# Mixture-of-experts layer: routing weights in the PSUM copy, and gathers that add into the residual

## The chip, the cores and the metric

The kernel runs on one NeuronCore of a Trainium2 chip. The metric is the device time of one execution in microseconds (us); lower is better. In the rows TensorE is called PE, VectorE DVE, ScalarE ACT, GpSimd POOL and SyncE SP.

## The reference

One inference step of a one-layer encoder: a token mixer (attention and a recurrent branch), then a mixture of experts, then a final norm. There are 512 prompt tokens and 128 sample tokens of 1024 numbers, 640 in all, in fp32. Only the part behind the token mixer matters here:

```python
def _hier_moe(xn, lp):
    ...
    top_v, top_i = lax.top_k(e_in, TOP_K_IN_GROUP)
    w_sel = jax.nn.softmax(top_v, axis=-1) * g_w
    e_ids = g_sel[:, None] * EXPERTS_PER_GROUP + top_i
    combine = jnp.sum(jax.nn.one_hot(e_ids, N_EXPERTS, dtype=f32) * w_sel[..., None], axis=1)
    y = jnp.zeros((n, D_MODEL), f32)
    for e in range(N_EXPERTS):
        h = jax.nn.silu(xt @ lp['w1'][e]) * (xt @ lp['w3'][e])
        y = y + combine[:, e:e + 1] * (h @ lp['w2'][e]).astype(f32)
    return y.astype(xn.dtype).reshape(shp)
...
    x = x + mix
    x = x + _hier_moe(_rmsnorm(x, lp['norm2_g']), lp)
...
    y_prompt = _rmsnorm(xp, final_norm_g)
    y_sample = _rmsnorm(xs, final_norm_g)
```

There are 16 experts with a hidden width of 512. Each token takes part in two of them, and the residual `x` gets the sum of the two outputs, each times its own weight.

## The kernel before

The kernel is one long program of stages with a barrier of all engines between them. On each engine the order of work is the order in which the code is written, and engines wait for one another at semaphores. Up to about 800 us it computes the token mixer, whose output projection leaves the residual of all 640 tokens in SBUF as `x2`, five tiles of 128 tokens by 1024 numbers.

*Routing (about 800 to 817 us).* For every token and each of its two choices (k = 0, 1) DVE works out a row (which block of 64 tokens) and a place in it; `slot` is 64 x row + place. Each of the 16 experts has one block, and further ones as its tokens need them. Ten pairs of one-hot tables, `at_place` (128 tokens x 128) and `at_block` (128 tokens x 38 rows), are multiplied on TensorE (L1491) to turn the lists around: which token stands at which place of which row.

*Experts (822 to 1164 us).* `each_block` runs one step for each block, in order, on every engine. In the step of block b TensorE computes its up-products (L1773, two halves), turns the hidden values of block b-1 (L1781), turns the tokens of block b+1 (`turn_tokens`, L1764) and computes the down-product of block b-1 (L1792). Weights come in three buffers, which SP refills when TensorE is done with an expert. DVE copies the turned tokens (`turned`) and hidden values (`hidden`) and computes the gated product `gg`; right after the first tokens it works out the routing weights `wgt` (L1875 to L1880). ScalarE copies the down-product from PSUM to `yb` and stores it in DRAM, in the rows of its block:

```python
nc.scalar.activation(yb[:, :], DNB[:, :], ACT.Copy).then_inc(y_ready, 1)
```

The place of an output in `yb` is the partition, so the routing weight of a row of `yb` is one number per partition.

*Last stage (1164 to 1195 us).* GpSimd gathers for every tile of 128 tokens the two output rows of each token from DRAM (ten indirect transfers of 128 rows of 4 KB, L1904). DVE multiplies each by its weight and adds it to `x2` (L1923, L1925), ScalarE sums the squares (L1935) and takes the root, DVE scales into `yo` (L1918), and SP stores the tile (L1945).

Of the kernel before, what the change touches and what calls it, by code (L numbers as in the profile page):

```python
# [14 lines left out]
P = 128  # L15
# [1048 lines left out]
def build_rest(nc, A, O, v):  # L1064
# [295 lines left out]
    def load2(eng, e, buf):  # L1360
        eng.dma_start(w2b[buf], w2s[bass.ds(e, 1)].rearrange("o p k n -> p (o k) n")).then_inc(w2_in[buf], 16)

    wo = (on[:, :, :, :].rearrange("p k t c -> p k (t c)"),
          late1[:, :, :, :].rearrange("p k j f -> p (k j) f"))
    st4 = ExitStack()
    g2 = sb("g2", [P, D], ctx=st4)
    xn2 = [sb(f"xn2_{i}", [P, D], ctx=st4) for i in range(2)]
# [20 lines left out]
    rowst = sb("rowst", [P, NE + 1], ctx=st4)  # L1388
    prev = sb("prev", [P, NE + 1], ctx=st4)
    past = sb("past", [P, 2 * TT, MAXOV], ctx=st4)  # L1390
    pr = sb("pr", [P, 5, 2, TT], ctx=st4)
    at_place = sb("at_place", [P, 2 * TT, P], ctx=st4)
    at_block = sb("at_block", [P, 2 * TT, NROWS], ctx=st4)
    r_in, mo_done, x2_ready, wr_ready = sem("r_in"), sem("mo_done"), sem("x2_ready"), sem("wr_ready")
    ss_ready, root4, xn2_ready = sem("ss_ready"), sem("root4"), sem("xn2_ready")
    xn2_stored = [sem(f"xn2_stored{i}") for i in range(2)]
# [267 lines left out]
    hT = sb("hT", [P, 2, P], ctx=st5)  # L1664
    yb = sb("yb", [P, HD], ctx=st5)
    gate = sb("gate", [P, 3], ctx=st5)
    TOKB, UPB, HIDB, DNB = bank[0], bank[2], bank[4], bank[5]

    gf_in, y_stored = sem("gf_in"), sem("y_stored")
    xt_done, xe_ready = sem("xt_done"), sem("xe_ready")  # L1670
# [34 lines left out]
    with nc.Block() as block:  # L1705
# [51 lines left out]
        @block.tensor  # L1757
        def _(pe):
            def turn_tokens(b):
                pe.wait_ge(xg_in, b * 16 + 16)  # L1760
                if not isinstance(b, int) or b > 0:
                    pe.wait_ge(xe_ready, b)
                for c in range(4):
                    mm = nc.tensor.transpose(TOKB[:, c * P:(c + 1) * P], xg[:, c * P:(c + 1) * P], ident)  # L1764
                mm.then_inc(xt_done, 1)

            def up(S, half):
                buf, n = S.up
                pe.wait_ge(w13_in[half][buf], n * UP_ARRIVED[half][buf])
                for c in range(4):  # L1770
                    k = half * 4 + c
                    for j in range(2):
                        mm = nc.tensor.matmul(UPB[j * SLOT:(j + 1) * SLOT, :],  # L1773
                                              xe[:, c, half * SLOT:(half + 1) * SLOT],
                                              up_rows(buf, k, k + 1)[:, 0, :, j * HF:(j + 1) * HF],
                                              start=(k == 0), stop=(k == KT - 1))
                mm.then_inc(up_done[half], 1)

            def turn_hidden():
                for c in range(2):  # L1780
                    mm = nc.tensor.transpose(HIDB[:, c * P:(c + 1) * P], gg[:, c * P:(c + 1) * P], ident)  # L1781
                mm.then_inc(ht_done, 1)

            def down(S):
                buf, n = S.down
                pe.wait_ge(y_ready, S.b)
                pe.wait_ge(ht_ready, S.b)
                pe.wait_ge(w2_in[buf], n * 16)
                for k in range(DNC):
                    j, c = k // 2, k % 2  # L1790
                    for x in range(2):
                        mm = nc.tensor.matmul(DNB[x * SLOT:(x + 1) * SLOT, :], hT[:, c, j * SLOT:(j + 1) * SLOT],  # L1792
                                              w2b[buf][:, k, x * HD:(x + 1) * HD],
                                              start=(k == 0), stop=(k == DNC - 1))
                mm.then_inc(down_done, 1)

            def step(S):
                if S.down is not None:
                    pe.wait_ge(gg_ready, S.b)
                pe.wait_ge(xe_ready, S.b + 1)  # L1800
                up(S, 0)
                if S.down is not None:
                    turn_hidden()
                up(S, 1)
                turn_tokens(S.b + 1)
                if S.down is not None:
                    down(S)

            def last(S):
                pe.wait_ge(gg_ready, S.b)  # L1810
                turn_hidden()
                down(S)

            turn_tokens(0)
            each_block(pe, step, last)

        @block.scalar
        def _(act):
            def outputs(n, d):

                act.wait_ge(y_stored, n * 32 + (CREDIT - 32))
                act.wait_ge(down_done, d + CREDIT)
                nc.scalar.activation(yb[:, :], DNB[:, :], ACT.Copy).then_inc(y_ready, 1)
                act.wait_ge(y_ready, n)
                for x in range(2):
                    act.dma_start(y_d[bass.ds((n - 1) * SLOT, SLOT), x * HD:(x + 1) * HD],
                                  yb[x * SLOT:(x + 1) * SLOT, :]).then_inc(y_stored, 16)

            def step(S):
                if S.down is not None:  # L1830
                    outputs(S.b, S.b - 1)
                act.wait_ge(up_done[1], S.b + 1)
                if S.down is not None:
                    act.wait_ge(s_ready, S.b)
                nc.scalar.activation(th[:, :], UPB[:, 0:HF], ACT.Tanh, scale=0.5).then_inc(th_ready, 1)

            def last(S):
                outputs(S.b, S.b - 1)
                outputs(S.b + 1, S.b)
                act.wait_ge(y_stored, S.b * 32 + (CREDIT + 32))  # L1840
                nc.scalar.activation(gate[:, 2:3], eps_t[:, 0:1], ACT.Copy)

            each_block(act, step, last)

        @block.vector
        def _(dve):
# [15 lines left out]
            def step(S):  # L1862
                if S.down is not None:
                    hidden(S)
                turned(S.b + 1)
                dve.wait_ge(th_ready, S.b + 1)
                nc.vector.scalar_tensor_tensor(gg[:, :], th[:, :], 1.0, UPB[:, 0:HF], ALU.add, ALU.mult) \
                    .then_inc(s_ready, 1)
                dve.wait_ge(s_ready, S.b + 1)
                nc.vector.scalar_tensor_tensor(gg[:, :], gg[:, :], 0.5, UPB[:, HF:FE], ALU.mult, ALU.mult) \  # L1870
                    .then_inc(gg_ready, 1)

            turned(0)
            weigh = Chain(dve, dve_w)
# [3 lines left out]
            weigh(nc.vector.reciprocal(sm[:, :, 13:14], sm[:, :, 12:13]))  # L1878
            weigh(nc.vector.tensor_scalar(wgt[:, 0, :], sm[:, :, 13], 1.0, None, ALU.mult))
            weigh(nc.vector.tensor_tensor(wgt[:, 1, :], sm[:, :, 13], sm[:, :, 9], ALU.mult))  # L1880
            each_block(dve, step, hidden)
    st5.close()
    stw.close()
# [2 lines left out]


    st6 = ExitStack()
    yg = [sb(f"yg{t}", [P, 2, D], ctx=st6) for t in range(TT)]
    sq6 = sb("sq6", [P, D], ctx=st6)  # L1890
    yo = [sb(f"yo{i}", [P, D], ctx=st6) for i in range(2)]
    ss6 = sb("ss6", [P, 3, TT], ctx=st6)
    yg_in = [sem(f"yg_in{t}") for t in range(TT)]
    yo_stored = [sem(f"yo_stored{i}") for i in range(2)]
    x3_ready, sq6_ready, root6, yo_ready, dve6 = sem("x3_ready"), sem("sq6_ready"), sem("root6"), sem("yo_ready"), sem("dve6")
    yp = O["y_prompt"].rearrange("b (t p) d -> p (b t) d", p=P)
    ysm = O["y_sample"].rearrange("b s d -> (b s) d")

    with nc.Block() as block:  # L1899
        @block.gpsimd  # L1900
        def _(pool):
            for t in range(TT):
                for k in range(2):
                    pool.indirect_dma_start(yg[t][:, k, :], None, y_d,  # L1904
                                            bass.IndirectOffsetOnAxis(ap=slot[:, k, t:t + 1], axis=0)) \
                        .then_inc(yg_in[t], 16)

        @block.vector
        def _(dve):
            chain = Chain(dve, dve6)  # L1910
            dve.wait_ge(gf_in, 16)

            def scale_out(t):
                dve.wait_ge(root6, t + 1)
                chain(nc.vector.reciprocal(ss6[:, 2, t:t + 1], ss6[:, 1, t:t + 1]))  # L1915
                if t >= 2:
                    dve.wait_ge(yo_stored[t % 2], 16 * (t // 2))
                nc.vector.scalar_tensor_tensor(yo[t % 2][:, :], x2[:, t, :], ss6[:, 2, t:t + 1], gf[:, :],  # L1918
                                               ALU.mult, ALU.mult).then_inc(yo_ready, 1)

            for t in range(TT):
                dve.wait_ge(yg_in[t], 32)
                chain(nc.vector.scalar_tensor_tensor(x2[:, t, :], yg[t][:, 0, :], wgt[:, 0, t:t + 1],  # L1923
                                                     x2[:, t, :], ALU.mult, ALU.add))
                nc.vector.scalar_tensor_tensor(x2[:, t, :], yg[t][:, 1, :], wgt[:, 1, t:t + 1],  # L1925
                                               x2[:, t, :], ALU.mult, ALU.add).then_inc(x3_ready, 1)
                if t >= 1:
                    scale_out(t - 1)
            scale_out(TT - 1)

        @block.scalar
        def _(act):
            for t in range(TT):
                act.wait_ge(x3_ready, t + 1)
                nc.scalar.activation(sq6[:, :], x2[:, t, :], ACT.Square, accum_out=ss6[:, 0, t:t + 1]) \  # L1935
                    .then_inc(sq6_ready, 1)
                act.wait_ge(sq6_ready, t + 1)
# [37 lines left out]
```

## Time and profile before

| | |
|---|---|
| median of 3 runs (lowest to highest) | 1200.2 us (1199.11 to 1200.98) |
| the profiled execution | 1196.84 us, span 1195.0 us |
| TensorE busy in the span | 1079.9 us |
| VectorE | 497.1 us |
| ScalarE | 268.0 us |
| GpSimd | 411.6 us |

Busy times overlap, and a busy engine is not always the one that sets the time. For a single stage one reads which wait ends last there, who released it, and what the DMA engines did meanwhile. The duration of an instruction in a timeline is its own; the bracket behind it is the time that its engine stood idle before it, with the one that released it.

### The profile page before, as it was taken

The numbers are of one execution on the slowest core, as the hardware profiler recorded it, in microseconds if no ns is written. First come the engines' busy times: TensorE is split into PE (matmuls) and PEld (weight loads), VectorE is DVE, ScalarE is ACT, GpSimd is POOL, SyncE is SP. The second block draws the span as 40 slices with busy tenths as digits, with TensorE's granted clock in tenths as the row PEclk, the third lists the DMA queues.
The fourth block names the chain that finished last, engine by engine and source line by source line (L and its number), as shares of the span: only waits on it lengthen the run. The fifth ranks groups of instructions, "written<-read, shape, count | busy, mean of one in ns | idle before, by whom it ended". The sixth has DMA issues, their size and how long they took to land. (4 is left out here: it accounts for less than half of the span.)

```text
span 1195.0 us, 19600 instructions
## 1 busy us (share of the span) xinstructions
PE 1079.9 (90%) x6868; PEld 779.4 (65%) x6869; DVE 497.1 (42%) x979; ACT 268.0 (22%) x586; POOL 411.6 (34%) x453
## 2 busy tenths in 40 slices
PE   5999999999999985999979999986999999999760
PEld 4888888889888874999979994543333333333220
DVE  4457777786868768300142121233111111111116
ACT  5215334252525334211210001210000000000002
POOL 3666372654738200656646640000110110101003
PEclk9999999999999997999989999996999999999895
DMA  7354334243334201422352218816999573389977
GB/s 232 98 147 128 88 100 116 71 133 92 106 101 128 81 1 36 141 83 75 105 185 70 80 30 314 341 60 250 333 397 397 178 283 123 123 305 398 397 261 263
DMA packets 186539, 204.74 MB, mean 171 GB/s; under 512 B 13607, under 2 KB 132391, under 8 KB 186486
## 3 DMA queue, kind: packets, MB, share of 16 engines
q1 hardware_dynamic: 174790, 177.79, 44.9%
q10 hardware_dynamic: 7936, 13.37, 3.4%
q0 software_dynamic: 3760, 12.85, 3.1%
q8 instruction: 36, 0.59, 0.2%
q14 instruction: 17, 0.14, 0.0%
HBM read 180.84 MB, written 22.95 MB: 171 GB/s over the span
## 5 line engine op out<-in xcount | busy, mean ns | idle before, releaser
L192 POOL TENSOR_TENSOR wh<-raw,zcol 128x256 fp32r<-128x256 f32 x152 | 105.2, 692 | 171.2 <-DMA raw<-in_w_in 162.3
L1773 PE MATMUL bank<-w,xe 128*64 128x512 f32 x576 | 136.1, 617 | 11.3 <-DMA w<-in_w 8.6
L195 POOL TENSOR_TENSOR wl<-raw,wh 128x256 fp32r<-128x256 f32 x152 | 119.1, 783 | 11.9
L512 PE MATMUL bank<-xh,wh 128*128 128x320 f32 x384 | 122.2, 318 | 0.0
L513 PE MATMUL bank<-xl,wh 128*128 128x320 f32 x384 | 118.7, 309 | 0.0
L514 PE MATMUL bank<-xh,wl 128*128 128x320 f32 x384 | 118.6, 309 | 0.0
L1745 POOL TENSOR_TENSOR gate<-gate 128x1 f32<-128x1 f32 x27 | 5.2, 193 | 285.1 <-DVE idx L1849 282.8
L1773 PEld LDWEIGHTS bank<-w,xe 128*64 128x64 f32 x576 | 40.9, 142 | 91.1 <-issue 78.8
L512 PE MATMUL bank<-wh,xh 128*128 128x256 f32 x320 | 93.3, 292 | 1.6 <-POOL wl L195 1.6
L1176 POOL TENSOR_TENSOR w3h<-wraw,zcol 128x1024 fp32r<-128x1024 f32 x32 | 60.9, 1903 | 88.1 <-PE bank L1219 84.4
L513 PE MATMUL bank<-wl,xh 128*128 128x256 f32 x320 | 90.2, 282 | 0.0
L514 PE MATMUL bank<-wh,xl 128*128 128x256 f32 x320 | 90.1, 281 | 0.0
L1217 PE MATMUL bank<-bh,w3h 128*128 128x320 f32 x256 | 80.0, 313 | 6.1 <-DVE bl L1299 6.1
L1180 POOL TENSOR_TENSOR w3l<-wraw,w3h 128x1024 fp32r<-128x1024 f32 x32 | 81.0, 2531 | 2.5
L1860 DVE COPY hT<-bank 128x256 f32<-128x256 f32 x27 | 11.5, 425 | 167.8 <-PE bank L1781 167.8
L1219 PE MATMUL bank<-bh,w3l 128*128 128x320 f32 x256 | 79.7, 311 | 0.0
L1218 PE MATMUL bank<-bl,w3h 128*128 128x320 f32 x256 | 79.7, 311 | 0.0
L1217 PE MATMUL bank<-xh,w3h 128*128 128x320 f32 x256 | 79.1, 309 | 0.0
L512 PEld LDWEIGHTS bank<-xh,wh 128*128 128x128 f32 x384 | 72.1, 188 | 10.5 <-issue 10.5
L1219 PE MATMUL bank<-xh,w3l 128*128 128x320 f32 x256 | 78.9, 308 | 0.0
L1218 PE MATMUL bank<-xl,w3h 128*128 128x320 f32 x256 | 78.9, 308 | 0.0
L513 PEld LDWEIGHTS bank<-xl,wh 128*128 128x128 f32 x384 | 72.2, 188 | 0.2 <-issue 0.2
(275 smaller groups left out, 2083.1 us busy)
## 6 DMA issues: line engine op xcount, KB each, us to landing
w<-in_w SPq DMA_DIRECT2D x44, 1024.0 KB, 15.7
w<-in_w SPq DMA_DIRECT2D x11, 2048.0 KB, 17.8
raw<-in_w_in SPq DMA_DIRECT2D x38, 512.0 KB, 4.8
late<-in_w SPq DMA_DIRECT2D x10, 1024.0 KB, 11.1
on<-in_w SPq DMA_DIRECT2D x5, 2048.0 KB, 15.5
kc<-in_cache_k SPq DMA_DIRECT2D x8, 1024.0 KB, 6.9
vc<-in_cache_v SPq DMA_DIRECT2D x8, 1024.0 KB, 6.0
wraw<-in_w_in SPq DMA_DIRECT2D x16, 512.0 KB, 3.9
```

The source lines that it names most:

```text
L192: nc.gpsimd.tensor_tensor(wh[:, k, j, :], r[:, k, :], zcol[:, 0:1].rearrange("p (a b) -> p a b", a=1) .to_broadcast([P, KT // PIECES, P]), ...
L195: ins = nc.gpsimd.tensor_tensor(wl[:, k, j, :], r[:, k, :], wh[:, k, j, :].bitcast(F32), ALU.subtract)
L512: nc.tensor.matmul(out, ah, bh, start=(k == 0), stop=False)
L513: nc.tensor.matmul(out, ah, bl, start=False, stop=False)
L514: mm = nc.tensor.matmul(out, al, bh, start=False, stop=(k == len(pairs) - 1))
L1176: nc.gpsimd.tensor_tensor(w3h[j][:, :, :], wraw[j][:, :, :], zcol3[:, 0:1].rearrange("p (a b) -> p a b", a=1).to_broadcast([P, KT, P]), AL ...
L1180: nc.gpsimd.tensor_tensor(w3l[j][:, :, :], wraw[j][:, :, :], w3h[j][:, :, :].bitcast(F32), ALU.subtract).then_inc(w3_split, 1)
L1217: nc.tensor.matmul(out, w3h[j][:, k, :], mh[:, k, c], start=(k == 0), stop=False)
L1218: nc.tensor.matmul(out, w3h[j][:, k, :], ml[:, k, c], start=False, stop=False)
L1219: mm = nc.tensor.matmul(out, w3l[j][:, k, :], mh[:, k, c], start=False, stop=(k == KT - 1))
L1773: mm = nc.tensor.matmul(UPB[j * SLOT:(j + 1) * SLOT, :], xe[:, c, half * SLOT:(half + 1) * SLOT], up_rows(buf, k, k + 1)[:, 0, :, j * HF:( ...
L1860: nc.vector.tensor_copy(hT[:, :, :].rearrange("p c q -> p (c q)"), HIDB[:, 0:2 * P]).then_inc(ht_ready, 1)
```

## The change

The tables `at_place` and the row numbers `pr` are kept through the expert stage. DVE fills `at_block` again, this time with the routing weight in the place of the token's number, and TensorE multiplies the ten pairs again, once, in the first step. The result, `wsl`, has for every place (partition) and every row (column) the weight of the token that stands there. ScalarE's copy from PSUM takes its scale from the column of its row, so the stored outputs are weighted already. In the last stage the buffers `yg` and the two additions on DVE are gone: each gather adds its rows into `x2` in the transfer (`compute_op=ALU.add`). All gathers of the first choice come first; a gather of the second choice waits for the first one of the same tile. ScalarE waits for both gathers of a tile instead of for DVE.

```diff
--- before.py
+++ after.py
@@ -1362,6 +1362,11 @@
 
     wo = (on[:, :, :, :].rearrange("p k t c -> p k (t c)"),
           late1[:, :, :, :].rearrange("p k j f -> p (k j) f"))
+    pr = sb("pr", [P, 5, 2, TT], ctx=stw)
+    at_place = sb("at_place", [P, 2 * TT, P], ctx=stw)
+    at_block = sb("at_block", [P, 2 * TT, NROWS], ctx=stw)
+    wsl = sb("wsl", [P, NROWS], ctx=stw)
+    wblk_ready, wsl_done, wsl_ready = sem("wblk_ready"), sem("wsl_done"), sem("wsl_ready")
     st4 = ExitStack()
     g2 = sb("g2", [P, D], ctx=st4)
     xn2 = [sb(f"xn2_{i}", [P, D], ctx=st4) for i in range(2)]
@@ -1388,9 +1393,6 @@
     rowst = sb("rowst", [P, NE + 1], ctx=st4)
     prev = sb("prev", [P, NE + 1], ctx=st4)
     past = sb("past", [P, 2 * TT, MAXOV], ctx=st4)
-    pr = sb("pr", [P, 5, 2, TT], ctx=st4)
-    at_place = sb("at_place", [P, 2 * TT, P], ctx=st4)
-    at_block = sb("at_block", [P, 2 * TT, NROWS], ctx=st4)
     r_in, mo_done, x2_ready, wr_ready = sem("r_in"), sem("mo_done"), sem("x2_ready"), sem("wr_ready")
     ss_ready, root4, xn2_ready = sem("ss_ready"), sem("root4"), sem("xn2_ready")
     xn2_stored = [sem(f"xn2_stored{i}") for i in range(2)]
@@ -1664,7 +1666,7 @@
     hT = sb("hT", [P, 2, P], ctx=st5)
     yb = sb("yb", [P, HD], ctx=st5)
     gate = sb("gate", [P, 3], ctx=st5)
-    TOKB, UPB, HIDB, DNB = bank[0], bank[2], bank[4], bank[5]
+    TOKB, UPB, HIDB, DNB, WSB = bank[0], bank[2], bank[4], bank[5], bank[6]
 
     gf_in, y_stored = sem("gf_in"), sem("y_stored")
     xt_done, xe_ready = sem("xt_done"), sem("xe_ready")
@@ -1803,6 +1805,12 @@
                     turn_hidden()
                 up(S, 1)
                 turn_tokens(S.b + 1)
+                if S.down is None:
+                    for n in range(2 * TT):
+                        pe.wait_ge(wblk_ready, n + 1)
+                        mm = nc.tensor.matmul(WSB[:, 0:NROWS], at_place[:, n, :], at_block[:, n, :],
+                                              start=(n == 0), stop=(n == 2 * TT - 1))
+                    mm.then_inc(wsl_done, 1)
                 if S.down is not None:
                     down(S)
 
@@ -1820,7 +1828,8 @@
 
                 act.wait_ge(y_stored, n * 32 + (CREDIT - 32))
                 act.wait_ge(down_done, d + CREDIT)
-                nc.scalar.activation(yb[:, :], DNB[:, :], ACT.Copy).then_inc(y_ready, 1)
+                act.wait_ge(wsl_ready, 1)
+                nc.scalar.activation(yb[:, :], DNB[:, :], ACT.Copy, scale=wsl[:, bass.ds(n - 1, 1)]).then_inc(y_ready, 1)
                 act.wait_ge(y_ready, n)
                 for x in range(2):
                     act.dma_start(y_d[bass.ds((n - 1) * SLOT, SLOT), x * HD:(x + 1) * HD],
@@ -1869,6 +1878,9 @@
                 dve.wait_ge(s_ready, S.b + 1)
                 nc.vector.scalar_tensor_tensor(gg[:, :], gg[:, :], 0.5, UPB[:, HF:FE], ALU.mult, ALU.mult) \
                     .then_inc(gg_ready, 1)
+                if S.down is None:
+                    dve.wait_ge(wsl_done, 1)
+                    nc.vector.tensor_copy(wsl[:, :], WSB[:, 0:NROWS]).then_inc(wsl_ready, 1)
 
             turned(0)
             weigh = Chain(dve, dve_w)
@@ -1878,6 +1890,10 @@
             weigh(nc.vector.reciprocal(sm[:, :, 13:14], sm[:, :, 12:13]))
             weigh(nc.vector.tensor_scalar(wgt[:, 0, :], sm[:, :, 13], 1.0, None, ALU.mult))
             weigh(nc.vector.tensor_tensor(wgt[:, 1, :], sm[:, :, 13], sm[:, :, 9], ALU.mult))
+            for n in range(2 * TT):
+                k, t = n // TT, n % TT
+                nc.vector.tensor_scalar(at_block[:, n, :], cst[:, K_RAMP:K_RAMP + NROWS], pr[:, 1, k, t:t + 1],
+                                        wgt[:, k, t:t + 1], ALU.is_equal, ALU.mult).then_inc(wblk_ready, 1)
             each_block(dve, step, hidden)
     st5.close()
     stw.close()
@@ -1886,24 +1902,25 @@
 
 
     st6 = ExitStack()
-    yg = [sb(f"yg{t}", [P, 2, D], ctx=st6) for t in range(TT)]
     sq6 = sb("sq6", [P, D], ctx=st6)
     yo = [sb(f"yo{i}", [P, D], ctx=st6) for i in range(2)]
     ss6 = sb("ss6", [P, 3, TT], ctx=st6)
     yg_in = [sem(f"yg_in{t}") for t in range(TT)]
     yo_stored = [sem(f"yo_stored{i}") for i in range(2)]
-    x3_ready, sq6_ready, root6, yo_ready, dve6 = sem("x3_ready"), sem("sq6_ready"), sem("root6"), sem("yo_ready"), sem("dve6")
+    sq6_ready, root6, yo_ready, dve6 = sem("sq6_ready"), sem("root6"), sem("yo_ready"), sem("dve6")
     yp = O["y_prompt"].rearrange("b (t p) d -> p (b t) d", p=P)
     ysm = O["y_sample"].rearrange("b s d -> (b s) d")
 
     with nc.Block() as block:
         @block.gpsimd
         def _(pool):
-            for t in range(TT):
-                for k in range(2):
-                    pool.indirect_dma_start(yg[t][:, k, :], None, y_d,
-                                            bass.IndirectOffsetOnAxis(ap=slot[:, k, t:t + 1], axis=0)) \
-                        .then_inc(yg_in[t], 16)
+            for k in range(2):
+                for t in range(TT):
+                    if k:
+                        pool.wait_ge(yg_in[t], 16)
+                    pool.indirect_dma_start(x2[:, t, :], None, y_d,
+                                            bass.IndirectOffsetOnAxis(ap=slot[:, k, t:t + 1], axis=0),
+                                            compute_op=ALU.add).then_inc(yg_in[t], 16)
 
         @block.vector
         def _(dve):
@@ -1919,19 +1936,12 @@
                                                ALU.mult, ALU.mult).then_inc(yo_ready, 1)
 
             for t in range(TT):
-                dve.wait_ge(yg_in[t], 32)
-                chain(nc.vector.scalar_tensor_tensor(x2[:, t, :], yg[t][:, 0, :], wgt[:, 0, t:t + 1],
-                                                     x2[:, t, :], ALU.mult, ALU.add))
-                nc.vector.scalar_tensor_tensor(x2[:, t, :], yg[t][:, 1, :], wgt[:, 1, t:t + 1],
-                                               x2[:, t, :], ALU.mult, ALU.add).then_inc(x3_ready, 1)
-                if t >= 1:
-                    scale_out(t - 1)
-            scale_out(TT - 1)
+                scale_out(t)
 
         @block.scalar
         def _(act):
             for t in range(TT):
-                act.wait_ge(x3_ready, t + 1)
+                act.wait_ge(yg_in[t], 32)
                 nc.scalar.activation(sq6[:, :], x2[:, t, :], ACT.Square, accum_out=ss6[:, 0, t:t + 1]) \
                     .then_inc(sq6_ready, 1)
                 act.wait_ge(sq6_ready, t + 1)
```

On TensorE, in the first step of the experts, before (the loads fetch the counts of the first expert; `w_0,xe` is the up-product of the next block):

```order
L1764 MATMUL bank<-cst,xg 128x128 x3
L1684 TENSOR_LOAD ovc
L1684 ISA x2
L1692 COMPARE_AND_BRANCH
L1684 TENSOR_LOAD ovp
L1684 ISA x2
L1684 TENSOR_LOAD ovp
L1684 ISA x2
L1693 UNCONDITIONAL_BRANCH
L1693 ISA
L1800 REGISTER_ALU [waits gg_ready]
L1773 MATMUL bank<-w_0,xe 64x512 [waits w13_in00,xe_ready]
```

and now, from the instruction behind that last turn of tokens (`cst,xg`) on:

```order
L1811 MATMUL bank<-at_block,at_place 128x38 [waits wblk_ready] x10
L1686 TENSOR_LOAD ovc
L1686 ISA x2
L1694 COMPARE_AND_BRANCH
L1686 TENSOR_LOAD ovp
L1686 ISA x2
L1686 TENSOR_LOAD ovp
L1686 ISA x2
L1695 UNCONDITIONAL_BRANCH
L1695 ISA
L1802 REGISTER_ALU [waits gg_ready]
L1775 MATMUL bank<-w_0,xe 64x512 [waits w13_in00,xe_ready]
```

The ten products stand between the turn of tokens and the counts; the next up-product still waits for `gg` and comes behind them.

On GpSimd, the end of the expert stage and the last stage, before (`gate` is a one-element step, `slot` holds the row numbers to gather):

```order
L1751 ISA
L1745 TENSOR_TENSOR gate<-gate 128x1 [waits held,xg_in]
L1705 UNCONDITIONAL_BRANCH
L1900 UNCONDITIONAL_BRANCH [waits barrier_Pool_Activation_PE_DVE_SP_gather]
L1904 DMA yg<-block_outputs,slot 128x1024 x10
```

and the same place now:

```order
L1753 ISA
L1747 TENSOR_TENSOR gate<-gate 128x1 [waits held,xg_in]
L1707 UNCONDITIONAL_BRANCH
L1915 UNCONDITIONAL_BRANCH [waits barrier_Pool_Activation_PE_DVE_SP_gather]
L1921 DMA x<-block_outputs,slot 128x1024 x5
L1921 DMA x<-block_outputs,slot 128x1024 [waits yg_in0]
L1921 DMA x<-block_outputs,slot 128x1024 [waits yg_in1]
L1921 DMA x<-block_outputs,slot 128x1024 [waits yg_in2]
L1921 DMA x<-block_outputs,slot 128x1024 [waits yg_in3]
L1921 DMA x<-block_outputs,slot 128x1024 [waits yg_in4]
```

Ten gathers that wait for nothing have become five such and five that each wait for one of the first five, and the destination is `x2` (printed `x`).

On DVE, the beginning of the last stage, before:

```order
L1908 UNCONDITIONAL_BRANCH [waits barrier_Pool_Activation_PE_DVE_SP_release]
L1923 SCALAR_TENSOR_TENSOR x<-yg,wgt,x 128x1024 [waits yg_in0,gf_in]
L1925 SCALAR_TENSOR_TENSOR x<-yg,wgt,x 128x1024 [waits dve6]
L1923 SCALAR_TENSOR_TENSOR x<-yg,wgt,x 128x1024 [waits yg_in1]
L1925 SCALAR_TENSOR_TENSOR x<-yg,wgt,x 128x1024 [waits dve6]
L1915 RECIPROCAL ss<-ss 128x1 [waits root6]
L1918 SCALAR_TENSOR_TENSOR yo<-x,ss,gf 128x1024 [waits dve6]
L1923 SCALAR_TENSOR_TENSOR x<-yg,wgt,x 128x1024 [waits yg_in2]
L1925 SCALAR_TENSOR_TENSOR x<-yg,wgt,x 128x1024 [waits dve6]
```

and the same place now:

```order
L1925 UNCONDITIONAL_BRANCH [waits barrier_Pool_Activation_PE_DVE_SP_release]
L1932 RECIPROCAL ss<-ss 128x1 [waits root6,gf_in]
L1935 SCALAR_TENSOR_TENSOR yo<-x,ss,gf 128x1024 [waits dve6]
L1932 RECIPROCAL ss<-ss 128x1 [waits root6]
L1935 SCALAR_TENSOR_TENSOR yo<-x,ss,gf 128x1024 [waits dve6]
L1932 RECIPROCAL ss<-ss 128x1 [waits root6]
L1935 SCALAR_TENSOR_TENSOR yo<-x,ss,gf 128x1024 [waits yo_stored0,dve6]
```

The two additions of each tile are gone; DVE waits for ScalarE's root (`root6`) from its first instruction on.

## Rows read from the trace of the kernel before

**Rows 1.** The head of the page of the profiled execution.

```profile
span 1195.0 us, 19600 instructions
```

**Rows 2.** TensorE's waits, 820 to 1165 us: in all, times, longest.

```profile
PE bank L1773 <- DMA w<-in_w: 8.6, 5, 4.0
...
PE bank L1773 <- DMA late<-in_w: 3.9, 2, 3.0
```

**Rows 3.** Timeline of TensorE, 800 to 1165 us: start, us, what, idle before.

```profile
799.93 1.93 PE L1461 MATMUL bank<-wr,x2T 128*128 128x20 f32 x16 [0.78 <-ACT x2T L1509]
...
811.78 4.46 PE L1491 MATMUL bank<-at_block,at_place 128*128 128x38 f32 x20 [3.78 <-DVE at_block L1639]
...
834.20 0.66 PE L1764 MATMUL bank<-cst,xg 128*128 128x128 f32 x4
836.75 3.65 PE L1773 MATMUL bank<-w,xe 128*64 128x512 f32 x16 [1.89 <-DVE gg L1870]
...
1095.17 3.65 PE L1773 MATMUL bank<-w,xe 128*64 128x512 f32 x16 [0.15 <-DMA w<-in_w]
```

**Rows 4.** Two stretches: busy us by engine; then TensorE clock, DMA share, GB/s.

```profile
1000.00:1025.00 25.00, 25.00 (x120) 8.24 (x116) 3.85 (x10) 1.96 (x4) 2.31 (x4) 1.00 0.21 51
...
1075.00:1100.00 25.00, 24.85 (x120) 8.54 (x118) 4.39 (x11) 2.35 (x5) 2.31 (x4) 1.00 1.04 399
```

**Rows 5.** The chain that ended last, 1164 to 1195 us, by line.

```profile
by line: DMA yg<-block_outputs,slot 18.2%; DVE yo L1918 16.6%; DVE x L1925 16.0%; DVE x L1923 15.9%; POOL yg L1904 9.1%; issue 6.4%; ACT sq L1935 3.7%; DVE ss L1915 1.6%; ACT ss L1938 1.0%; PEldq L1899 0.1%
```

**Rows 6.** Timeline of the last stage, all engines.

```profile
1164.80 0.96 POOL L1904 DMA_INDIRECT yg<-block_outputs,slot  x1 [8.45 <-PEq L1899]
...
1171.03 1.28 DVE L1923 SCALAR_TENSOR_TENSOR x<-yg,wgt,x 128x1024 f32<-128x1024 f32 x1 [14.95 <-DMA yg<-block_outputs,slot]
...
1174.22 1.28 DVE L1923 SCALAR_TENSOR_TENSOR x<-yg,wgt,x 128x1024 f32<-128x1024 f32 x1 [0.58 <-DMA yg<-block_outputs,slot]
...
1176.62 1.02 POOL L1904 DMA_INDIRECT yg<-block_outputs,slot  x1 [0.30 <-issue]
...
1188.59 1.06 ACT L1935 ACTIVATE sq<-x 128x1024 f32<-128x1024 f32 x1 [2.44 <-DVE x L1925]
...
1190.30 1.28 DVE L1918 SCALAR_TENSOR_TENSOR yo<-x,ss,gf 128x1024 f32<-128x1024 f32 x1
```

**Rows 7.** Four stretches of the last stage, columns as in rows 4.

```profile
1166.00:1168.00 2.00, 0.00 (x0) 0.00 (x0) 0.00 (x0) 0.00 (x0) 1.63 (x2) 0.50 0.67 158
1168.00:1178.00 10.00, 0.00 (x0) 0.00 (x0) 6.28 (x6) 3.87 (x6) 7.50 (x8) 0.50 0.99 373
1178.00:1184.00 6.00, 0.00 (x0) 0.00 (x0) 5.89 (x7) 1.75 (x5) 0.00 (x0) 0.50 0.91 332
...
1191.80:1193.60 1.80, 0.00 (x0) 0.00 (x0) 0.00 (x0) 0.00 (x0) 0.00 (x0) 0.50 0.83 330
```

**Rows 8.** Timeline of DVE, routing and expert stages.

```profile
811.33 0.30 DVE L1639 TENSOR_SCALAR at_block<-cst,pr 128x38 f32<-128x38 f32 x1
...
825.58 0.17 DVE L1880 TENSOR_TENSOR wgt<-sm 128x5 f32<-128x5 f32 x1
834.97 0.69 DVE L1855 COPY xe<-bank 128x512 f32<-128x512 f32 x1 [9.22 <-PE bank L1764]
...
840.81 0.42 DVE L1860 COPY hT<-bank 128x256 f32<-128x256 f32 x1 [4.31 <-PE bank L1781]
```

**Rows 9.** Lines 1237 and 1823 alone: min/median/max ns; idle before them.

```profile
L1237 ACT ACTIVATE bh<-bank,subln x12: 469/687/692, 473.5 to 481.4; 128x512 fp32r<-128x512 f32 x8, 128x256 fp32r<-128x256 f32 x4
...
L1823 ACT ACTIVATE yb<-bank x28: 597/597/598, 836.2 to 1159.9; 128x512 f32<-128x512 f32 x28
...
  PE bank L1792: 104.0, 27
```

**Rows 10.** DMA queues and issues from 1164 to 1195 us.

```profile
q0 software_dynamic: 1440, 5.24, 47.7%
...
yg<-block_outputs,slot POOLq DMA_INDIRECT x10, 5.8
```

## The prediction

> **What bounds the kernel now.** The page's head gives a span of 1195.0 us [rows 1]. The profiled execution took 1196.84 us, 1.84 more than its span and 3.4 us (0.28%) less than the median of the three runs, 1200.2. The sum below is made against the span; the difference is then put on the median. A change of 0.2% (2.4 us) is about what a measurement of this kernel can tell from no change.
>
> The change touches the expert stage (824 to 1164 us) and the last stage (1164 to 1195), so I looked at these two alone. In the list of TensorE's waits of the expert stage the largest are for weights, 8.6 + 3.9 us [rows 2]. TensorE's timeline places them: after a wait of 1.89 us for the first `gg` it stands still for nothing until 1095.17, where the first wait for weights is 0.15 us long [rows 3]. The DMA moves 51 GB/s at 1000 to 1025 us and 399 at 1075 to 1100 [rows 4]. So up to about 1090 TensorE sets the pace and the DMA catches up with it and then idles; the crowded end begins with refills that TensorE's progress releases. A delay of TensorE early in the loop is therefore not absorbed: everything up to the last store moves by it.
>
> In the last stage the chain that ended last is mostly DVE's, in near equal parts the two additions (L1923, L1925) and the scaling (L1918) of a tile [rows 5]. The first tile's rows are ready at 1171.03, and from the second tile's, at 1174.22, DVE never waits again [rows 6]. GpSimd issues the tenth gather at 1176.62 already. The reader is to see two things here. First, the end is set by DVE, 3.9 us a tile. Second, the DMA engines stand close behind it: from 1168 to 1178 they are 99% busy at 373 GB/s with the gathers alone, and 91% busy until 1184 [rows 7]. The DMA has no free half in this stage.
>
> **The change, part by part.**
>
> *Weights by block and slot.* DVE makes ten 128x38 tables (0.30 us each) right after `wgt` is done, at 825.75; TensorE needs them at 834.86 and DVE has nothing else until its copy at 834.97 [rows 3, 8]. That is 3 us at most in a gap of 9: nothing. If the gap were gone, the ten would cost up to 3 us.
>
> *Ten fp32 products on TensorE.* They stand behind the second token transpose, which ends at 834.86, and ahead of the counts that TensorE fetches and of the next up-products, which start at 836.75 after the 1.89 us wait for `gg` [rows 3]. Price: eight products of 128 rows by 20 columns, shown as sixteen passes, took 1.93 us, 0.121 a pass; ten fp32 products are 20 passes, 2.4 us, ending at 837.3, or 0.5 us late. The same ten products took 4.46 us in the routing stage, but there DVE fed them one at a time [rows 3]; that gives 839.3, 2.6 us late. Fetching the counts may also come behind the products and give back some of the 1.89 us; 0.5 plus 1.89 is inside this bound. I take **+1.2 us**, nearer the unpaced row, and keep 0.5 to 2.6. It is carried to the end, as said above. A gain is excluded, since nothing on TensorE goes away. DVE's copy of the 38 columns waits for these products; behind it is `hidden`, which is next wanted at 840.81 [rows 8], so that copy costs nothing.
>
> *The scaled copy of the outputs.* Its scale is now a column instead of a number. The ScalarE copy of the same 128x512 size with a column as its scale took 687 ns, and today's takes 597. ScalarE's slack in a block covers that (it idles 104 us in all before 27 of the 28 copies, 3.9 us each) [rows 9], but the last two copies are on the path: TensorE waits for the one, the last stores for the other. **+0.2 us.** One more semaphore in the wait is free, being long set.
>
> GpSimd's first gather, now at 1164.80, so goes out at 1166.2.
>
> *The additions on DVE.* Ten instructions of 1.28 us and their steps leave the chain, 2.6 us of each tile's 3.9. DVE would then need 1.5 us a tile and end 3.0 us after the last tile's rows (1188.59 to 1191.58, Square to `yo`), with 3.4 us of store and close behind that (1191.58 to 1195.0) [rows 1, 6]. So the new end is the last landing plus 6.4 us. The end stays where it is if the last rows land at 1188.6.
>
> *The gathers that add.* This is the disputed price; no transfer of before adds anything. A plain gather is 0.524 MB, and ten are 5.24 MB [rows 10]. At 373 GB/s [rows 7] one is 1.41 us of all engines. An added row needs its old `x2` row too: as many bytes again read from SBUF. The nearest row for reading SBUF is the last store: 330 GB/s at 0.83 busy, 398 at full, 1.32 us for a tile [rows 7]. If the two reads go through the same engines one after the other, a gather is 2.73 us; if the second read goes on beside the first, it stays 1.41. I take **2.73**, because engines that are 99% busy at copying rows have, by the trace, no room to take in a second stream of the same size.
>
> The Trainium skill (Collectives: The Full Stack, "The bandwidth ceiling: the fold count and why AG ≠ RS ≠ AR") says the same of reductions in DMA: an addition needs two source reads on one read ring and ran at 32.35 GB/s where the plain transfer ran at 62.28. By that ratio of 1.93 a gather would be 2.72 us; no run here shows it yet.
>
> *The sum.* Data flowed for 1.34 of the 2 us before 1168, so it began at 1166.7 [rows 7], and now at 1168.1. At 1.41 us each the second and fourth gather would be through at 1169.5 and 1172.3; DVE had them at 1171.03 and 1174.22 [rows 6], so I use a lag of 1.7. All first-choice gathers go first, then all second-choice ones. Ten at 2.73 end at 1195.4 without stores. The sixth, which completes tile 0, lands at 1186.2, its store begins at 1189.2, the next at 1191.9 and 1194.6; two and a half of these, 3.3 us, share the engines ahead of the last gather. It lands at 1198.7 + 1.7 = 1200.4, and the span ends at 1206.8: **+11.8 us, 1212 us** on the median. GpSimd's new waits (for the first gather of the same tile) cost nothing: the first five are out by 1172.8 and at 2.73 us of data each the queue always holds several; DVE and ScalarE, 1.5 us a tile, wait for data throughout.
>
> **The rivals.**
>
> *The addition is free in the transfer (ends faster).* Ten at 1.41 end at 1182.2; tile 0's store takes 0.7 us of that, the last rows land at 1184.6, and the span ends at 1191.0: 4.0 us less, 1196 us. For it: the row would be added while it is written, and reads from SBUF and HBM may use different paths. Against it: the 99% above. It decides below 1.74 us a gather (12 us of end for each us of price: 1188.6 - 1184.6 = 4.0, /12 = 0.33). From 1.54 to 1.94 the result cannot be told from no change.
>
> *Adding costs more than a second read.* If each row is read, added and written back with the engine held twice over (1.41 + 2 x 1.32 = 4.05 us), ten end at 1208.6, three stores add 4.0, and the span ends at 1220.7: +25.7, 1226 us. For it: these are 4 KB rows, one by one, each with a round trip. Against it: plain gathers of such rows reach full rate.
>
> *GpSimd becomes the bound.* Ten plain gathers go out at 1.31 us each (1164.80 to 1176.62 in nine steps) [rows 6]. If an adding one takes GpSimd twice as long while its data stays at 1.41, the tenth is issued at 1189.8, is there 5.8 us later (the median of the plain ones [rows 10]), and the span ends at 1202.0: +7.0, 1207 us. At 2.73 us of data it would not show at all.
>
> **How the numbers follow.** Forecast, 2.4 to 3.2 us a gather: 0.47, by itself 1207 to 1218. Free or nearly (below 1.54): 0.23, around 1196. In between, no change (1.54 to 1.94): 0.10. GpSimd, or 1.94 to 2.4: 0.08. Over 3.2: 0.12, around 1226. Faster 0.23, same 0.10, slower 0.67. The range from 1195.5 to 1223 leaves about a tenth at each end, the quickest free case and the dearest additions; the bounds of the TensorE term, -0.7 and +1.4, lie inside.
>
> **What would show it.** Right: the gathers' queue takes about twice its share of the engines for the same bytes written; ScalarE's Square waits on the gathers about 2.7 us a tile; DVE has nothing but reciprocals and scaling after 1164; the up-products of block 1 start at 837 to 838 instead of 836.75. The prediction is wrong if the tenth landing comes before 1190, if the tenth GpSimd issue is late by itself, or if the expert stage moves by more than 3 us.

## The result and the profile after

The changed kernel takes 1208.25 us in the median of four runs (1206.1 to 1209.85), the kernel before 1200.19. The ratio is 1.0067 with a 95% interval of 1.0049 to 1.0084: slower by 8.1 us, 0.67%. A second measurement, in another session, gave 1.0090 (1.0074 to 1.0107). The profiled execution took 1208.23 us with a span of 1206.5. The spans of the two profiles differ by 11.5 us, more than the medians, because the profiled execution of before was a quick one; 1.3 us of it is there before the expert stage starts. So I compare stages, each from its own first event.

In the expert stage, these are rows of the timeline of the changed kernel, all engines, at the place of [rows 3, 8]:

```profile
827.09 2.18 DVE L1895 TENSOR_SCALAR at_block<-cst,pr,wgt 128x38 f32<-128x38 f32 x10
...
836.07 2.32 PE L1811 MATMUL bank<-at_block,at_place 128*128 128x38 f32 x20
...
837.38 0.42 DVE L1879 SCALAR_TENSOR_TENSOR gg<-gg,bank 128x256 f32<-128x256 f32 x1
...
838.42 0.20 DVE L1883 COPY wsl<-bank 128x38 f32<-128x38 f32 x1 [0.62 <-PE bank L1811]
...
838.63 3.65 PE L1775 MATMUL bank<-w,xe 128*64 128x512 f32 x16 [0.24 <-issue]
838.85 0.69 ACT L1832 ACTIVATE yb<-bank,wsl 128x512 f32<-128x512 f32 x1 [2.77 <-DVE wsl L1883]
```

The ten tables take DVE 2.18 us while it would wait in any case, the ten products 2.32 us of TensorE. From TensorE's first instruction of the stage to the up-product of block 1 it is now 14.65 us (823.98 to 838.63), and was 14.06 (822.69 to 836.75): 0.6 us more. The scaled copy takes 0.69 us instead of 0.60. From the same first instruction to GpSimd's first gather the stage is 1.0 us longer (343.14 against 342.11).

The last stage, at the place of [rows 6], again from the timeline of all engines:

```profile
1167.12 1.57 POOL L1921 DMA_INDIRECT x<-block_outputs,slot  x1 [8.59 <-PEq L1914]
...
1183.95 1.55 POOL L1921 DMA_INDIRECT x<-block_outputs,slot  x1 [0.45 <-DMA x<-block_outputs,slot]
1186.24 1.06 ACT L1945 ACTIVATE sq<-x 128x1024 f32<-128x1024 f32 x1 [20.08 <-DMA x<-block_outputs,slot]
...
1191.37 1.06 ACT L1945 ACTIVATE sq<-x 128x1024 f32<-128x1024 f32 x1 [1.00 <-DMA x<-block_outputs,slot]
...
1193.87 1.06 ACT L1945 ACTIVATE sq<-x 128x1024 f32<-128x1024 f32 x1 [1.03 <-DMA x<-block_outputs,slot]
...
1196.85 1.06 ACT L1945 ACTIVATE sq<-x 128x1024 f32<-128x1024 f32 x1 [1.50 <-DMA x<-block_outputs,slot]
1197.71 1.28 DVE L1935 SCALAR_TENSOR_TENSOR yo<-x,ss,gf 128x1024 f32<-128x1024 f32 x1 [4.67 <-DMA out_y_prompt<-yo]
...
1201.75 1.28 DVE L1935 SCALAR_TENSOR_TENSOR yo<-x,ss,gf 128x1024 f32<-128x1024 f32 x1 [1.29 <-DMA out_y_prompt<-yo]
1203.06 0.33 SPq L1955 DMA_DIRECT2D out_y_sample<-yo  x1
```

Three things have changed places. ScalarE, not DVE, waits for the gathers, and for the later tiles their rows come 2.5 to 3.0 us apart. GpSimd's tenth gather goes out 16.8 us after the first; one is 1.85 us behind the other, where it was 1.24 to 1.31. And DVE, which has only five scalings left, stands still for 4.67 us in the middle and 1.29 at the end because both `yo` buffers wait to be stored. Of the 11.5 us between the two spans, 1.3 are there before the expert stage, 1.0 come in it and 9.2 in the last stage (39.4 us from GpSimd's first issue to the end, where it was 30.2). Stretches of the same stage, with the columns of [rows 4], answer to [rows 7]:

```profile
1179.00:1187.00 8.00, 0.00 (x0) 0.00 (x0) 0.00 (x0) 0.76 (x1) 5.43 (x4) 0.50 1.06 210
1187.00:1191.00 4.00, 0.00 (x0) 0.00 (x0) 1.82 (x4) 3.30 (x7) 0.00 (x0) 0.50 1.07 211
1191.00:1195.00 4.00, 0.00 (x0) 0.00 (x0) 1.15 (x2) 2.57 (x5) 0.00 (x0) 0.50 1.05 213
1195.00:1197.00 2.00, 0.00 (x0) 0.00 (x0) 0.00 (x0) 0.46 (x3) 0.00 (x0) 0.50 1.00 361
```

The engines are as full as before, at 210 GB/s of rows landed instead of 373: 0.524 MB at 210 is 2.50 us a gather. Only when the gathers are through does the rate jump to 361. The DMA queues of the changed kernel from 1164 to 1199 us (packets, MB, share of the engines):

```profile
q0 software_dynamic: 1440, 5.24, 78.3%
q1 hardware_dynamic: 288, 1.05, 7.4%
```

As many packets and bytes as in [rows 10], but 0.783 x 35 = 27.4 us of all engines, where it was 0.477 x 31 = 14.8.

### The profile page after: what moved, and what is told of

It reads as the page before. It is cut to its first block and busy times, and to the rows that moved or that the text cites. A ratio compares the mean times of both kernels' runs of the same rounds, so it can differ in the third digit from the quotient of the medians.

```text
span 1206.5 us, 19668 instructions
## 1 busy us (share of the span) xinstructions
PE 1084.6 (90%) x6888; PEld 783.8 (65%) x6889; DVE 484.8 (40%) x980; ACT 269.6 (22%) x586; POOL 417.8 (35%) x453
## 5 line engine op out<-in xcount | busy, mean ns | idle before, releaser
L1869 DVE COPY hT<-bank 128x256 f32<-128x256 f32 x27 | 11.5, 425 | 163.7 <-PE bank L1783 163.7
```

## The experiments

The table has the ratio of each kernel's runs to those of the kernel before in the same session (with a 95% interval; it is not the quotient of the medians that the text names), and the last stage of its profiled execution, from GpSimd's first issue to the end of the span. The second figure is free of what varies earlier in the program. Four of the kernels leave out or change part of the sum, as their expectations say.

| kernel | ratio to before (95%) | last stage, us |
|---|---|---|
| before | 1 | 30.2 |
| changed | 1.0067 (1.0049 to 1.0084) | 39.4 |
| changed, second time | 1.0090 (1.0074 to 1.0107) | 39.2 |
| changed, plain gathers, nothing added | 0.9982 (0.9969 to 0.9996) | 28.2 |
| changed, five `yo` buffers | 1.0064 (1.0041 to 1.0087) | 36.5 |
| the same, second time | 1.0060 (1.0042 to 1.0079) | 37.2 |
| weights in the copy alone | 1.0005 (0.9990 to 1.0021) | 30.3 |
| changed, adding rows of 2 KB | 1.0017 (1.0000 to 1.0035) | 32.7 |
| plain rows of 2 KB | one run, 1195.8 us | 25.8 |
| changed, adding but not indirect | one run, 1208.4 us | 38.2 |
| before, scaling off DVE | 1.0023 (1.0013 to 1.0034) | 33.1 |

### Plain gathers, nothing added

```diff
-pool.indirect_dma_start(x2[:, t, :], None, y_d,
-                        bass.IndirectOffsetOnAxis(ap=slot[:, k, t:t + 1], axis=0),
-                        compute_op=ALU.add).then_inc(yg_in[t], 16)
+pool.indirect_dma_start(yg[t][:, k, :], None, y_d,
+                        bass.IndirectOffsetOnAxis(ap=slot[:, k, t:t + 1], axis=0)).then_inc(yg_in[t], 16)
```

> The changed kernel with its ten gathers in the same order and with the same waits, but plain, into buffers of their own; the sum of the experts' outputs into the residual is left out. Theory A (the adding in the transfer costs a second read of as many bytes): GpSimd's pitch goes back from 1.85 to about 1.25 us, ten gathers take about 14 us of the engines instead of 25, the last rows land some 9 to 11 us earlier, and the time is 1195 to 1199 us, below the kernel before. Rival B (the order of the gathers and GpSimd's waits cost the time): pitch and landings stay and the time is above 1204. Rival C (the loss lies in the expert stage): also above 1204.

The time is 1196.3 us against 1199.3. GpSimd's pitch is 1.24 us again, as its tenth gather in the timeline and the queue's line for 1164 to 1195 us show (0.456 x 31 = 14.1 us of the engines):

```profile
1176.41 0.94 POOL L1922 DMA_INDIRECT yg<-block_outputs,slot  x1 [0.37 <-DMA yg<-block_outputs,slot]
```

```profile
q0 software_dynamic: 1440, 5.24, 45.6%
```

So neither the order of the gathers, nor the waits on GpSimd, nor the expert stage makes the loss; the addition in the transfer does, 13.3 us of the engines for ten, and the last stage is 11.2 us longer with it.

### Weights in the copy alone

The changed kernel with the gathers and additions of before, DVE's two instructions without weights:

```diff
+chain(nc.vector.tensor_tensor(x2[:, t, :], yg[t][:, 0, :], x2[:, t, :], ALU.add))
+nc.vector.tensor_tensor(x2[:, t, :], yg[t][:, 1, :], x2[:, t, :], ALU.add).then_inc(x3_ready, 1)
```

> The first half of the change alone: weights applied in the copy from PSUM, plain gathers in the old order, DVE adds them unweighted with two instructions a tile as before. By the profile of the changed kernel the expert stage is 1.0 us longer (0.6 on TensorE, the rest ScalarE), and the last stage is that of before: 1201 us, +1.0. Rival C (the loss lies in the expert stage): 1204 or more.

1199.5 against 1199.3 us: the first half of the change can't be told from none (the interval, -1.2 to +2.5 us, holds the expected +1.0 as well). The last stage is that of before, to 0.1 us.

### Rows of 2 KB, adding and plain

Two kernels ask by what the price goes. Both gather rows of 512 columns, one adds and one does not:

```diff
-pool.indirect_dma_start(x2[:, t, :], None, y_d,
+pool.indirect_dma_start(x2[:, t, 0:HD], None, y_d.rearrange("t (j c) -> (t j) c", j=2),
```

> The changed kernel, but each adding gather moves 2 KB a row instead of 4 KB (512 of the 1024 columns, and of other rows; the rest of the sum is left out). If the price goes by bytes, a gather takes about 1.25 us of the engines, GpSimd at 1.85 us a gather sets the pace, the engines are busy about 0.7 of the time and the last rows land near 1188: 1197 to 1201 us. If it goes by rows (a round trip for each read, add and write back), landings stay 2.5 us apart with the engines full and the time stays at 1205 to 1209.

The time, 1200.6 us, is within the first range, but neither mechanism came true. The engines are not 0.7 busy but 0.92 in the mean from 1169 to 1187, and the last tile's Square starts at 1190.71, 23.7 us after GpSimd's first issue; it was 29.7 with whole rows. The queue's line from 1164 to 1195 us gives 0.587 x 31 = 18.2 us for ten, 1.82 each:

```profile
q0 software_dynamic: 1440, 2.62, 58.7%
```

That is two thirds of the price of a row twice as long (2.74). Whether the rest is dear adding or dear short rows, the plain counterpart had to tell:

> The plain gathers of the first experiment, with 2 KB a row instead of 4 KB (and of other rows; half the rows and the additions are left out). It is the measure for the adding gathers of 2 KB, which took 1.82 us of the engines each by their queue's share. If adding doubles the engines' work whatever the row's length, a plain one takes 0.9 to 1.0 us here (1.42 at 4 KB). If adding has a fixed cost by the row beside the second read, a plain one takes 0.71 (half of 1.42), and 0.4 us of the 1.82 are by the row.

The line of the same queue in the same stretch of this kernel:

```profile
q0 software_dynamic: 800, 2.62, 30.0%
```

0.300 x 31 = 9.3 us, 0.93 each: the first of the two cases, by one profile each. Adding costs 2.74 / 1.41 = 1.94 times the plain gather at 4 KB a row, and 1.82 / 0.93 = 1.96 times at 2 KB. Short rows are dearer by themselves, and adding about doubles what there is at both lengths. The pair of 2 KB differs in one thing more: the plain rows went in 800 packets, the adding ones in 1440. The Trainium skill's ratio for reductions (Collectives: The Full Stack, "The bandwidth ceiling: the fold count and why AG ≠ RS ≠ AR"), 62.28 / 32.35 = 1.93, is close to both. The reason that it gives, a second source read, is not shown by these runs: they show the time alone.

### Adding, but not indirect

```diff
-pool.indirect_dma_start(x2[:, t, :], None, y_d,
-                        bass.IndirectOffsetOnAxis(ap=slot[:, k, t:t + 1], axis=0),
-                        compute_op=ALU.add).then_inc(yg_in[t], 16)
+pool.dma_start(x2[:, t, :], y_d[(k * TT + t) * P:(k * TT + t + 1) * P, :],
+               accum_op=ALU.add).then_inc(yg_in[t], 16)
```

> The changed kernel with ten adding transfers of the same size that are not indirect: 128 consecutive rows of the stored outputs into the same tiles, in the same order and from the same queue; the choice of rows by slot is left out. If the adding itself costs (Theory A), the gathers' queue takes as much of the engines as now, some 2.5 us a transfer, and the time is that of the changed kernel, 1205 to 1209. If the cost comes of adding row by row from scattered rows, it falls to 1.4 to 1.9 us a transfer and 1197 to 1202.

1208.4 us, in one run. The queue's line from 1164 to 1206 us:

```profile
q0 software_dynamic: 1440, 5.24, 64.9%
```

0.649 x 42 = 27.3 us for ten, as with scattered rows. GpSimd needs less for each (0.85 us and a wait), and the last tile's Square starts 28.9 us after GpSimd's first issue, where it was 29.7. So the 1.85 us of the indirect ones are not what sets the pace; between these two profiles they are worth 0.8 us.

### Five output buffers

```diff
-yo = [sb(f"yo{i}", [P, D], ctx=st6) for i in range(2)]
+yo = [sb(f"yo{i}", [P, D], ctx=st6) for i in range(TT)]
...
-                if t >= 2:
-                    dve.wait_ge(yo_stored[t % 2], 16 * (t // 2))
```

> The changed kernel with five output buffers yo instead of two, so that no scaling waits for a store. If those waits set the end (last rows at 1196.9, last scaling only at 1201.8 in the profile of the changed kernel), the last scaling starts about 1.7 us after the last rows' Square begins, and the time falls by 3 us, to about 1205. Rival: the stores queue up behind the adding gathers and the DMA engines set the end in any case; then the time stays at 1207 to 1209.

In the timeline of this kernel the last scaling starts 1.70 us after the last Square, as expected:

```profile
1196.58 1.06 ACT L1943 ACTIVATE sq<-x 128x1024 f32<-128x1024 f32 x1 [1.51 <-DMA x<-block_outputs,slot]
...
1198.28 1.28 DVE L1933 SCALAR_TENSOR_TENSOR yo<-x,ss,gf 128x1024 f32<-128x1024 f32 x1
```

The last stage is 2.9 us shorter, but the changed kernel had not run in that session, and against its ratio from another one no gain was to be seen. So both ran again side by side:

> The changed kernel once more, beside the same kernel with five output buffers and on the same chip. Theory A keeps it 7 to 9 us above the kernel before.

> The changed kernel with five output buffers yo, a second time, to be set against the changed kernel of the same call. In the profiles its last stage, from GpSimd's first gather to the end, is 2.9 us shorter (36.5 against 39.4). If that is what the two buffers cost, it is 2 to 4 us below the changed kernel here, and 4 to 6 above the kernel before. Rival: no difference.

1208.8 and 1206.4 us; 1.0090 and 1.0060. The intervals overlap a little, the size is the expected one, and the profiles agree (39.2 and 37.2 us of last stage). From the last Square to the end it is 9.65 and 9.13 us with two buffers, 6.52 and 6.36 with five. The two buffers cost 2 to 3 us, which is shown in the profiles and likely in the times.

### A way without adding in the transfer

If DVE's 3.9 us a tile set the end of the kernel before, other engines might take the scaling. ScalarE multiplies by the root's inverse, GpSimd by the norm's weights, for tiles 0 to 2:

```diff
+nc.scalar.activation(yo[t][:, :], x2[:, t, :], ACT.Copy, scale=ss6[:, 2, t:t + 1]).then_inc(xs_ready, 1)
...
+nc.gpsimd.tensor_tensor(yo[t][:, :], yo[t][:, :], gf[:, :], ALU.mult).then_inc(yo_done[t], 1)
```

> The kernel before (plain gathers, weights on DVE), but DVE's last scaling of tiles 0 to 2 is done by ScalarE (times the root's inverse, a column) and GpSimd (times the norm's weights), with five output buffers. If DVE's 3.9 us a tile set the end and the DMA engines come next, the last gather's rows (near 1184) plus 2.6 of additions, 3.0 to the last yo and 3.4 of store give an end 2 to 3 us earlier: 1197 to 1198. Rival: GpSimd's products (1.9 us each) or DVE slowed beside GpSimd eat it up, and the time stays within 1 us of the kernel before.

Expected were 1197 to 1198 us; it took 1201.6, against 1198.9 for the kernel before: slower, by 0.23%. The timeline of its last stage shows why:

```profile
1180.61 2.34 POOL L1913 TENSOR_TENSOR yo<-yo,gf 128x1024 f32<-128x1024 f32 x1 [0.60 <-ACT yo L1950]
1180.66 3.38 DVE L1933 SCALAR_TENSOR_TENSOR x<-yg,wgt,x 128x1024 f32<-128x1024 f32 x1
...
1185.32 3.47 DVE L1933 SCALAR_TENSOR_TENSOR x<-yg,wgt,x 128x1024 f32<-128x1024 f32 x1
1185.37 2.35 POOL L1913 TENSOR_TENSOR yo<-yo,gf 128x1024 f32<-128x1024 f32 x1 [2.42 <-ACT yo L1950]
```

The addition beside a GpSimd product takes 3.4 us instead of 1.28, 2.1 to 2.2 more, nearly the product's whole time, where moving the scaling away saved 1.3. For three tiles that is an estimated 6.5 us lost and 3.9 saved, and the last stage is 2.9 us longer. The Trainium skill (SBUF — State Buffer, "Who interferes with whom") says that a VectorE instruction with two SBUF inputs contends with a GpSimd instruction that reads SBUF. The trace agrees; I had not weighed it. No kernel of this study that computes everything beats the kernel before.

## Why the prediction was right

**The price of an adding gather** was the step on which all hung, and it held: 2.73 us was forecast from the plain gather and the price of a store, and the queue's share gives 2.74. By landed bytes the pace is 2.50 us in the steady stretch, where the engines show as 1.06 busy. Plain gathers in the same order bring the time back below before, which shows that the adding is the cause. That the working fits to 0.01 us is in part luck: it priced the addition as a store of as many bytes, 1.32 us at 4 KB a row and so 0.66 at 2 KB, where 1.82 - 0.93 = 0.89 was measured. The 2 KB pair speaks for a factor of about two, and no run shows what the engines do in the second half of the time.

**The stores' share of the engines** was mis-sized. I let two and a half stores, 3.3 us, delay the last gather. They did not get in: from 1191 to 1195 the rate is 213 GB/s with two stores waiting, and 210 without. The first was issued at 1190.62, and in the queues of the changed kernel the stores have moved this much of their 1.05 MB by 1195 us (packets, MB, share of the engines; window 1164 to 1195):

```profile
q1 hardware_dynamic: 8, 0.03, 0.3%
```

It is not the adding that keeps them out. The trace of before had it already: its first store, issued at 1178.25 with plain gathers still queued, moved next to nothing until 1181 and landed after 6.2 us (window 1178 to 1181; the second line is the store's issue, with its size and the us to landing):

```profile
q1 hardware_dynamic: 9, 0.04, 3.0%
...
out_y_prompt<-yo SPq DMA_DIRECT2D x1, 512.0 KB, 6.2
```

In the kernel with the weights in the copy alone it was 6.0 us. Where plain gathers were all but through before the first store, it was 2.7. The sum gave the stores a full share all the same. The last rows landed 29.7 us after GpSimd's first issue; the forecast was 34.2. The stores are 3.3 us of these 4.5. The remaining 1.2 I cannot split cleanly: 2.50 us a gather would give 2.3, but the rate was lower at first (119 GB/s from 1169 to 1171, 198 from 1171 to 1179).

**"The new end is the last landing plus 6.4 us"** failed, and it is the same fact seen from its other side. The first store took 7.0 us, as the chain that ended last in the changed kernel shows (start, us, what), and `yo` had two buffers:

```profile
1189.30 1.30 DVE yo L1935
1190.60 0.02 issue
1190.62 7.00 DMA out_y_prompt<-yo
...
1197.71 1.29 DVE yo L1935
...
1199.02 2.63 DMA out_y_prompt<-yo
...
1201.75 1.28 DVE yo L1935
```

It came to 9.65 us (1196.85 to 1206.5); with five buffers it is the 6.4 of the sum to 0.1 us. I had written that DVE and ScalarE wait for data throughout, and missed the wait on the buffers, which the order of before and after shows. The two errors, 4.5 us less and 3.3 us more, nearly cancel: 39.4 us of last stage where the sum had 40.6. That the total came so near is luck; the direction and the main part of the size are not.

**The expert stage**: 1.4 us forecast, 1.0 in the profile, with 0.6 for the ten products (1.2 was taken, within bounds of 0.5 and 2.6) and the copies' 0.09 each as read from the nearest row. The weights alone measure +0.05% with an interval from -0.10 to +0.21. The tables on DVE cost nothing, as said.

**The additions that left DVE** were worth less than their 13 us, since the DMA engines stood close behind. The rival in which adding is free had 4 us less than before; the plain gathers, which add nothing, gave 0.18% less (0.04 to 0.31), about 2 us. By its profile what is missing is again the two buffers: before its third and fifth scaling DVE waits 1.32 and 1.29 us for stores. No run has plain gathers with five buffers, so this is argued and not shown.

**GpSimd as the bound** did not come: its pitch rose by half, to 1.85 us, not to double, and where it issues faster, in the transfers that are not indirect, the last rows land only 0.8 us earlier.

Of the 12 us forecast on the median, 8.1 and 9.9 were measured in two sessions (medians, each against its own before). The profile's own span differs by 11.5; a single profile's span can be several us off, since single runs of before lay between 1193 and 1202, and so the stages were compared each from its own first event.

## What to carry to other kernels

An addition in the transfer took the DMA engines about as long as two transfers, at rows of 2 and of 4 KB. Before moving additions into gathers, look at the DMA share of that stretch: where it is near 1 with the plain gathers alone, as here, every addition saved on an engine (1.3 us for 128x1024) is paid for with as much on the DMA (1.1 to 1.3), and the transfer is the one that all tiles wait for. When work moves from an engine to the DMA, count the output buffers again: a store that is issued while gathers are queued lands late, after 6 to 7 us here.

## What I had not expected of the hardware

- A store of 0.5 MB that SP issues while gathers are queued hardly moves until they are nearly through: the first one landed after 7.0 us beside adding gathers and after 6.2 and 6.0 beside plain ones, where stores with no gathers queued took 2.6 to 2.7. Why the queue of the stores gets so little there stays open.
- Plain gathers of 2 KB rows show 800 packets in their queue for 1280 rows, adding ones 1440, as many as with rows of 4 KB.
- GpSimd takes 1.55 us to issue an adding indirect gather of 128 rows, 0.94 for a plain one; rows half as long change neither.
- A DVE addition of 128x1024 takes 3.4 us instead of 1.28 beside a GpSimd product of the same size, which itself takes 2.34.
